# Far-field T5 bias in scaled copies of V, and both sub-heads in one step, in an encoder trunk

**Trace summary.** The page is one execution under the profiler, slowest core; times in us unless marked ns, Lnnn a source line. Parts: engine busy times, 40 slices in busy tenths (PEclk is TensorE's granted clock), DMA queues, the critical chain, the costliest instruction groups (busy, mean ns, idle before and its releaser), DMA issues.

```text
span 8819.0 us, 129536 instructions; the slowest of 8 cores (8788.7 to 8819.0 us)
## 1 busy us (share of the span) xinstructions
PE 6785.6 (77%) x38909; PEld 3155.0 (36%) x39456; DVE 5044.0 (57%) x7171; ACT 4348.8 (49%) x6991; POOL 799.2 (9%) x688
## 2 busy tenths in 40 slices
PE   4888875877679578887887888887888755779598
PEld 3776852333234332323232232323232222333244
DVE  3666642555511267676777767676877723556211
ACT  4333434333223557575766757575757734333233
POOL 1000013000033200000000000000000031000133
PEclk9999988998889789998999989998999887999799
DMA  3111034111243300000000000000000053111432
GB/s 104 36 41 44 33 102 162 54 53 52 86 139 122 110 18 1 16 1 16 1 11 6 1 16 1 16 1 15 1 8 1 1 174 111 50 52 33 157 115 94
DMA packets 264585, 452.71 MB, mean 51 GB/s; under 512 B 16352, under 2 KB 205024, under 8 KB 255712
## 3 DMA queue, kind: packets, MB, share of 16 engines
q1 hardware_dynamic: 263904, 444.38, 15.6%
HBM read 314.32 MB, written 130.02 MB: 50 GB/s over the span
## 4 chain that ended last, share of the span: by engine, by line
PE 46%; DVE 22%; issue 10%; ACT 9%; DMA 8%; POOL 4%; DVEq 1%; SPq 0%; ACTq 0%; POOLq 0%
PE p_pO L674 12%; PE p_pS L625 8%; PE p_pS L530 5%; DVE s_tmp L644 5%; PE p_pf L944 4%; DVE s_t L868 3%; DVE s_t L865 3%; ACT s_ge L872 3%; PE p_pS L545 2%; DMA s_aTb<-aT 2%; PE p_pSum L678 2%; DVE s_acc L686 2%; ACT s_PT L638 2%; DVE s_t L862 2%; POOL s_x L771 2%
## 5 line engine op out<-in xcount | busy, mean ns | idle before, releaser
L638 ACT ACTIVATE s_PT<-p_pS,s_t5c 128x512 bf16<-128x512 f32 x3360 | 2081.3, 687 | 533.3 <-DVE s_acc L686 393.8
L686 DVE TENSOR_TENSOR s_acc<-s_acc,s_PT 128x512 f32<-128x512 f32 x2944 | 2072.4, 704 | 401.9 <-ACT s_PT L638 81.7
L674 PE MATMUL p_pO<-s_PT,s_V 128*128 128x512 bf16 x4033 | 1612.0, 400 | 597.0 <-ACT s_PT L638 466.2
L625 PE MATMUL p_pS<-s_QT,s_KT 128*128 128x512 bf16 x3975 | 1591.8, 400 | 10.6 <-ACT s_PT L638 7.2
L674 PEld LDWEIGHTS p_pO<-s_PT,s_V 128*128 128x128 bf16 x4096 | 408.3, 100 | 2005.1 <-issue 1925.5
L845 PE MATMUL p_pg<-s_hT,s_wi 128*128 128x512 bf16 (+2 forms) x3072 | 697.3, 365 | 220.8 <-ACT s_gsb L853 147.2
L849 PE MATMUL p_pv<-s_hT,s_wi 128*128 128x510 bf16 (+1 forms) x3168 | 686.2, 357 | 166.9 <-DVE s_aTb L875 92.2
L944 PE MATMUL p_pf<-s_wout,s_aTb 128*128 128x512 bf16 x2752 | 637.0, 389 | 188.8 <-DMA s_aTb<-aT 89.9
L872 ACT ACTIVATE s_ge<-s_t,s_cb 128x510 f32<-128x510 f32 (+1 forms) x396 | 267.3, 675 | 1009.7 <-DVE s_t L868 1009.7
L318 DVE TENSOR_SCALAR s_stat<-s_stat 128x1 f32<-128x1 f32 x256 | 39.4, 154 | 972.8 <-ACT s_junk L364 972.8
L635 ACT ACTIVATE s_PT<-p_pS 128x512 bf16<-128x512 f32 x736 | 429.0, 596 | 303.4 <-PE p_pS L630 183.0
(11 more groups left out here) (110 smaller groups left out, 8924.3 us busy)
## 6 DMA issues: line engine op xcount, KB each, us to landing
xs<-s_x SPq DMA_DIRECT2D x96, 512.0 KB, 3.0
s_xr<-xs SPq DMA_DIRECT2D x96, 512.0 KB, 4.4
s_wst<-win SPq DMA_DIRECT2D x24, 1536.0 KB, 7.6
s_aTb<-aT SPq DMA_DIRECT2D x32, 1024.0 KB, 6.0
s_wst<-wqkv SPq DMA_DIRECT2D x48, 512.0 KB, 6.2
aT<-s_aTb SPq DMA_DIRECT2D x32, 765.0 KB, 5.4
s_wst<-wout SPq DMA_DIRECT2D x22, 1024.0 KB, 5.4
s_nst<-nab SPq DMA_DIRECT2D x16, 1344.0 KB, 6.7
```

Source lines behind the costliest of these rows:

```text
L625: c.op("pe", lambda e: e.matmul(ps.t[:], lhsT=KT.t[:, m, kc * 128:(kc + 1) * 128], rhs=QT.t[:, J * 512:(J + 1) * 512], start=True, stop=no ...
L638: c.op("act", lambda e: e.activation(out=pt.t[:], in_=ps.t[:], func=AF.Exp, bias=t5c.t[:, h, bi:bi + 1]), reads=[ps, t5c], writes=[pt])
L674: c.op("pe", lambda e: e.matmul(pO[m].t[:], lhsT=V.t[:, kc, :], rhs=pt.t[:], start=(kc == 0), stop=(kc == NT - 1)), reads=[V, pt], writes= ...
L686: c.op("dve", lambda e: e.tensor_tensor(out=ac.t[:], in0=ac.t[:], in1=pt.t[:], op=ALU.add), reads=[pt, ac], writes=[ac])
```

**Old kernel.**

| | us |
|---|---|
| median of 2 runs | 8894.3 (8820.34 to 8968.26) |
| the profiled execution | 8820.34 |
| its span on the slowest core | 8819.0 |
| PE busy in the span | 6785.6 (77%) |
| DVE busy | 5044.0 (57%) |
| ACT busy | 4348.8 (49%) |
| PE busy in the stretch 4000 to 4500 us | 405.50 of 500 |
| DVE busy in that stretch | 374.20 of 500 |
| ACT busy in that stretch | 330.90 of 500 |

**Task.**

```python
lam_full = exp(sum(lam[0] * lam[1])) - exp(sum(lam[2] * lam[3])) + lambda_init
# per head (8), sub-head m (2, of width 64), query block
bias = t5_table[t5_bucket(kpos[None, :] - qpos[:, None])]   # one value per head
s = einsum('bhmqd,bhmkd->bhmqk', qb, k) + bias[None, :, None]
a = softmax(s, axis=-1)
w = a[:, :, 0] - lam_full * a[:, :, 1]
o = einsum('bhqk,bhkd->bhqd', w, v)                          # v of width 128
o = rms_norm(o, subln_g) * (1.0 - lambda_init)
```

**Change tried.** The exp no longer gets the far bias. Three copies of V are kept, as they are and multiplied by the exp of either far bias, and far chunks use the copy of their side; the sums use ones scaled in the same way, or a multiply-add on VectorE. One step now covers both sub-heads: its scores lie in one PSUM tile of two banks, and one exp covers 1024 columns. The sums of every second chunk and of the last four go to matmuls. There are two score tiles in place of three, the look-ahead is one step in place of two, the closing of both sub-heads is no longer deferred, and the last normalisation matmul takes a score tile in place of a buffer of its own.

```diff
-        V = c.sb("V", [128, NT, 128], BF16)
+        V3 = c.sb("V3", [128, 3, NT, 128], BF16)
         sst = c.sb("sst", [128, 1152], F32, dma=True)
         strip = c.sb("strip", [128, 1152], BF16)
         t5c = c.sb("t5c", [128, 8, 2], F32, dma=True)
+        eb = c.sb("eb", [128, 8, 2], F32)
+        onesx = c.sb("onesx", [128, 2, 128], BF16)
...
-        PT = c.ring("PT", 4, [128, 512], BF16)
+        PT = c.ring("PT", 4, [128, 2, 512], BF16)
         OTh = c.ring("OTh", 2, [128, S], BF16, dma=True)
         tmp = c.ring("tmp", 10, [128, 512], F32)
-        accr = c.ring("acc", 4, [128, 512], F32)
-        SUM_PE_EVERY = 4
-        pS = c.ring("pS", 3, [128, 512], F32, psum=True)
+        accr = c.ring("acc", 3, [128, 2, 512], F32)
+        SUM_PE_EVERY = 2
+        pS = c.ring("pS", 2, [128, 2, 512], F32, psum=True)
         pO = [c.ps("pO%d" % a, [128, 512], F32) for a in range(2)]
         pSum = [c.ps("pSum%d" % a, [128, 512], F32) for a in range(2)]
-        pst = c.ps("pst", [128, 512], F32)
+        view = lambda p: p.t[:, 0, :]
...
+        c.op("act", lambda e: e.activation(out=eb.t[:], in_=t5c.t[:], func=AF.Exp), reads=[t5c], writes=[eb])
...
+            def v_evac(p, tb, h=h):
+                pv = view(p).rearrange("p (a b) -> p a b", a=4)
+                c.op("dve", lambda e: e.tensor_copy(out=V3.t[:, 0, tb * 4:(tb + 1) * 4, :], in_=pv), reads=[p], writes=[V3])
+                for side in range(2):
+                    c.op("act", lambda e, side=side: e.activation(out=V3.t[:, 1 + side, tb * 4:(tb + 1) * 4, :], in_=pv,
+                                                                  func=AF.Copy, scale=eb.t[:, h, side:side + 1]),
+                         reads=[p, eb], writes=[V3])
+            self.qkv_compute(wb, hT, QT, KT, None, pS, view=view, v_evac=v_evac)
...
+            for side in range(2):
+                c.op("dve", lambda e, side=side: e.tensor_scalar(out=onesx.t[:, side, :], in0=self.ones_b.t[:],
+                                                                 scalar1=eb.t[:, h, side:side + 1], scalar2=None, op0=ALU.mult),
+                     reads=[self.ones_b, eb], writes=[onesx])
...
-            steps = [(J, m, kc) for J in range(NB) for m in range(2) for kc in range(NT)]
+            steps = [(J, kc) for J in range(NB) for kc in range(NT)]
             state = {}
             tts = {}
             accs = {}
 
             def stage_a(s):
-                J, m, kc = steps[s]
-                pl, ph = 64 * m, 64 * m + 64
+                J, kc = steps[s]
                 off = kc * 128 - J * 512
                 near = -256 < off < 640
                 ps = pS.next()
-                c.op("pe", lambda e: e.matmul(
-                    ps.t[:], lhsT=KT.t[:, m, kc * 128:(kc + 1) * 128], rhs=QT.t[:, J * 512:(J + 1) * 512],
-                    start=True, stop=not near), reads=[KT, QT], writes=[ps], inc=not near)
+                for m in range(2):
+                    c.op("pe", lambda e, m=m: e.matmul(
+                        ps.t[:, m, :], lhsT=KT.t[:, m, kc * 128:(kc + 1) * 128], rhs=QT.t[:, J * 512:(J + 1) * 512],
+                        start=True, stop=not near), reads=[KT, QT], writes=[ps], inc=(m == 1 and not near))
                 if near:
                     u0 = 512 - off
-                    c.op("pe", lambda e: e.matmul(
-                        ps.t[:], lhsT=self.ident.t[:], rhs=strip.t[:, u0:u0 + 512], start=False, stop=True),
-                        reads=[self.ident, strip], writes=[ps])
+                    for m in range(2):
+                        c.op("pe", lambda e, m=m: e.matmul(
+                            ps.t[:, m, :], lhsT=self.ident.t[:], rhs=strip.t[:, u0:u0 + 512], start=False, stop=True),
+                            reads=[self.ident, strip], writes=[ps], inc=(m == 1))
                 pt = PT.next()
-                if near:
-                    c.op("act", lambda e: e.activation(out=pt.t[:], in_=ps.t[:], func=AF.Exp), reads=[ps], writes=[pt])
-                else:
-                    bi = 0 if off < 0 else 1
-                    c.op("act", lambda e: e.activation(out=pt.t[:], in_=ps.t[:], func=AF.Exp, bias=t5c.t[:, h, bi:bi + 1]),
-                         reads=[ps, t5c], writes=[pt])
-                state[s] = pt
+                c.op("act", lambda e: e.activation(out=pt.t[:].rearrange("p a b -> p (a b)"),
+                                                   in_=ps.t[:].rearrange("p a b -> p (a b)"), func=AF.Exp),
+                     reads=[ps], writes=[pt])
+                side = 0 if near else (1 if off < 0 else 2)
+                state[s] = (pt, side)
...
+                    pst = pS.next()
+                    c.op("pe", lambda e: e.matmul(pst.t[:, 0, :], lhsT=self.ones_f.t[:], rhs=sq.t[:], start=True, stop=True),
                          reads=[self.ones_f, sq], writes=[pst])
...
-            def stage_b(s, ot):
-                J, m, kc = steps[s]
-                pt = state.pop(s)
-                c.op("pe", lambda e: e.matmul(
-                    pO[m].t[:], lhsT=V.t[:, kc, :], rhs=pt.t[:], start=(kc == 0), stop=(kc == NT - 1)),
-                    reads=[V, pt], writes=[pO[m]], inc=(kc % SUM_PE_EVERY != 0))
-                if kc % SUM_PE_EVERY == 0:
-                    c.op("pe", lambda e: e.matmul(
-                        pSum[m].t[:], lhsT=self.ones_b.t[:], rhs=pt.t[:], start=(kc == 0), stop=False),
-                        reads=[self.ones_b, pt], writes=[pSum[m]])
+            def stage_b(s, ot, h=h):
+                J, kc = steps[s]
+                pt, side = state.pop(s)
+                pe_sum = (kc % SUM_PE_EVERY == 0) or kc >= NT - 4
+                for m in range(2):
+                    c.op("pe", lambda e, m=m: e.matmul(
+                        pO[m].t[:], lhsT=V3.t[:, side, kc, :], rhs=pt.t[:, m, :], start=(kc == 0), stop=(kc == NT - 1)),
+                        reads=[V3, pt], writes=[pO[m]], inc=(m == 1 and not pe_sum))
+                if pe_sum:
+                    lw = self.ones_b.t[:] if side == 0 else onesx.t[:, side - 1, :]
+                    for m in range(2):
+                        c.op("pe", lambda e, m=m: e.matmul(
+                            pSum[m].t[:], lhsT=lw, rhs=pt.t[:, m, :], start=(kc == 0), stop=False),
+                            reads=[self.ones_b, onesx, pt], writes=[pSum[m]], inc=(m == 1))
                 else:
-                    ac = accs[(J, m)] if (J, m) in accs else accs.setdefault((J, m), accr.next())
-                    if kc == 1:
-                        c.op("dve", lambda e: e.tensor_copy(out=ac.t[:], in_=pt.t[:]), reads=[pt], writes=[ac])
+                    first = (J not in accs)
+                    if first:
+                        accs[J] = accr.next()
+                    ac = accs[J]
+                    a2 = ac.t[:].rearrange("p a b -> p (a b)")
+                    p2 = pt.t[:].rearrange("p a b -> p (a b)")
+                    if first and side == 0:
+                        c.op("dve", lambda e: e.tensor_copy(out=a2, in_=p2), reads=[pt], writes=[ac])
+                    elif first:
+                        c.op("dve", lambda e: e.tensor_scalar(out=a2, in0=p2, scalar1=eb.t[:, h, side - 1:side], scalar2=None,
+                                                              op0=ALU.mult), reads=[pt, eb], writes=[ac])
+                    elif side == 0:
+                        c.op("dve", lambda e: e.tensor_tensor(out=a2, in0=a2, in1=p2, op=ALU.add), reads=[pt, ac], writes=[ac])
                     else:
-                        c.op("dve", lambda e: e.tensor_tensor(out=ac.t[:], in0=ac.t[:], in1=pt.t[:], op=ALU.add),
-                             reads=[pt, ac], writes=[ac])
+                        c.op("dve", lambda e: e.scalar_tensor_tensor(out=a2, in0=p2, scalar=eb.t[:, h, side - 1:side], in1=a2,
+                                                                     op0=ALU.mult, op1=ALU.add), reads=[pt, ac, eb], writes=[ac])
                 if kc == NT - 1:
-                    def fin_m(J=J, m=m):
-                        ac = accs.pop((J, m))
-                        c.op("pe", lambda e: e.matmul(pSum[m].t[:], lhsT=self.ones_f.t[:], rhs=ac.t[:], start=False, stop=True),
-                             reads=[self.ones_f, ac], writes=[pSum[m]])
-                        post_m(J, m)
-                        if m == 1:
-                            post_j(J, ot)
-                    deferred.append([3, fin_m])
+                    def fin_j(J=J):
+                        ac = accs.pop(J)
+                        for m in range(2):
+                            c.op("pe", lambda e, m=m: e.matmul(pSum[m].t[:], lhsT=self.ones_f.t[:], rhs=ac.t[:, m, :],
+                                                               start=False, stop=True),
+                                 reads=[self.ones_f, ac], writes=[pSum[m]])
+                            post_m(J, m)
+                        post_j(J, ot)
+                    fin_j()
 
```

(47 more changed lines are left out.)

**Outcome.** New time over old: 1.0337, so slower.

The changed kernel is slower. Over the runs with an undisturbed clock its time is 1.0337 times that of the kernel before (95% interval 1.0319 to 1.0355): the fastest run took 9111.68 us, the fastest of the kernel before 8816.29 us. The medians of all runs, 9338.68 us (13 runs, 9111.68 to 9580.61) and 8978.05 us (12 runs, 8816.29 to 9226.0), are higher because in many runs of both kernels the cores of a die had a lower granted TensorE clock (down to 0.80, where the others show 0.91 and 0.90); the ratio leaves these out. The profiled execution of the changed kernel took 9116.48 us, at a span of 9115.2 us and a clock of 0.908 to 0.910 on all cores.

The account below looks back on a forecast made before the run. The prediction took the exp-to-exp chain with one step of look-ahead, plus an undeferred block end, to bound dense attention: 59 us a block against 55, 4 us more 64 times, 256 us onto 8820, so 9080 us, range 8850 to 9300.

Parts of the forecast that it names:

- Worse is the end of a block: Dense attention, block end: both sub-heads finish undeferred, next PV waits 8.1 us for two reciprocals and two multiplies.
- three times about 1 us: Block end: closing matmul, end matmul borrowing a score buffer, and slowed clock after the stall, about 1 us each.
- the old reciprocals' cost: Kernel before, dense attention: each 3.36 us reciprocal backs VectorE up; a block is about 55 us, exps 64 x 0.687 = 44.
- the chains alone: Sixteen chains a block, 2.9 us for two pairs, with near-diagonal bias matmuls 48 us, against 44 before the reciprocals' cost.
- The strongest way to the other side: Dense attention: scores run ahead, ScalarE alone paces, block 32 x 1.06 + 9 or 43 us, about 8050 us; faster by over 2%: 0.22.

**Why the prediction was right and where it was wrong.**

**The direction and the size of the loss were right.** The forecast was a block of 59 us in place of 55, so 4 us more for each of 64 blocks, 256 us over the profiled execution of the kernel before, or about 9080 us. The traces have 58.2 in place of 54.4 us for a block inside a head. The fastest runs are 295 us apart (9111.68 against 8816.29 us), a ratio of 1.0337 (1.0319 to 1.0355): 228 us from the blocks, about 65 us from the projections, which the forecast did not have.

**The main cause is the order of TensorE's queue with a look-ahead of one step.** The forecast said that two score tiles and one step of look-ahead make a chain, from the exp of a step through its matmul with V (PV), its sum matmuls and the scores of two steps on to the exp of those scores, of 2.9 us for two steps. The chain is there in the trace at 2.77 us, with the exp at 1.02 where 1.06 was taken and the two hand-overs at 0.15 us each where 0.39 together was taken. ScalarE works 1.94 us of it and TensorE needs 2.16 us, so neither engine is full. It is shown by a run with the look-ahead at two and all else as changed, so with two score tiles still: the period fell to 2.16 us and the time by 461 us, to 8651.11 us, where the kernel before took 8810.57 us on the same chip. (Of its runs one other, at a lower granted clock, took 8753.40 us; the ratio to the kernel before is 0.9859, with an interval of 0.9714 to 1.0004, so the gain over that kernel is not certain, the one over the changed kernel is.) A run with fewer sum matmuls and correspondingly more adds on VectorE took 8971.80 us, 140 us less than the changed kernel: shortening the chain helps even when it gives VectorE 504 us more work. The whole of the expected gain, 482 us less exp time on ScalarE (2510.3 to 2028.2 us) and 1018 us less of VectorE's busy time (5044.0 to 4026.0 us), went into waits, while the whole kernel became longer. Nor is folding the bias into V what costs the time: the kernel before with the fold alone took 1.0052 of its time (0.9987 to 1.0117).

**The step that failed as a cause is "Worse is the end of a block".** The stall was foretold rightly as a sight: two reciprocals and two products in a row, 8.1 us after the closing matmuls; the trace has them from 4347.64 to 4355.85 us, 8.2 us, and ScalarE waits 8.45 us there. The sentence makes the stall the larger part of the loss, and the runs show next to none of the loss in it. TensorE stops as long as before: 3.12 and 3.68 us in a row once a block, where the kernel before stopped 3.35 us at the end of either sub-head (110 stops of 2.5 to 5 us with 374 us in all, 112 with 409 us before; only the stop at the end of each of the eight heads grew, by 3.2 us). With every reciprocal replaced by a copy the changed kernel took 403 us less, but the kernel before took 438 us less, and the difference between the two kernels stayed, at 335 us. The old, deferred close paid for the same 3.36 us twice a block, as VectorE's backlog, for which ScalarE stood still. And with the stall itself taken away, by copying the output and sum tiles out of PSUM first, the time fell by 97 us only, since the reciprocals then held up VectorE's adds and the four exp tiles ran full (ScalarE waited 4.82 us for VectorE in that run). The forecast's own sum says the same as the runs, against its words: it has 8.1 us and three times about 1 us for the new end, 11 us, and 55 less 44, also 11 us, for the old reciprocals' cost; its 4 us a block are the chains alone, 48 against 44 us.

**A term was missing: the projections.** The forecast took some 48 us a head for both kernels. The two further copies of V are made by ScalarE one after the other, behind VectorE's copy, and the score tile they read is one of two in place of three. Each of 64 projection steps takes 6.25 us in place of 5.24, 65 us in all. The kernel before with the fold alone, which makes the same copies with three tiles, kept 5.24 us.

**The time itself, 9080 us with a range to 9300, was placed on the level of one profiled execution, and that step failed.** The median of the changed kernel's 13 runs is 9338.68 us, outside the range, while its four fastest lie at 9111.68 to 9123.92. The kernel before had already shown 8820.34 and 8968.26 us, and the forecast added its 256 us to the lower one: "so about 9080 us from the 8820 of the profiled execution". Over 12 runs the median of the kernel before is 8978.05 us. Of the 259 us between 9080 and the median measured, 158 are this level, about 40 the size of the loss (295 in place of 256 us), and about 65 that the changed kernel's median lies 227 us above its fastest run where that of the kernel before lies 162 us above its own. A median over runs needed the spread of the kernel before in it. That the fastest runs came within 40 us of 9080 owes something to luck too: the chain was taken too long by 0.14 us for two steps, and the projections were left out.

**The strongest way to the other side was the right one to name.** The forecast put it as scores running so far ahead that ScalarE alone sets the pace, with 8050 us. They don't run ahead in the changed kernel. In the run with the look-ahead at two, where they do, the pace is set by TensorE's ten matmuls (2.16 us for two steps), not by ScalarE, and the stall at the block's end stays; so the time is 8651, not 8050 us.

That a reciprocal is so dear on VectorE, 3.36 us where a product of the same 512 columns takes 0.69, is in line with the Trainium skill, "VectorE: DVE Perf Modes", section "First, the fixed hardware budget", which tells of an iterative divide with a repeat count of 8; the trace shows a factor of 4.9 between whole instructions.

What stays open: batching the sub-heads was not run without the fold, the deferred close was not put back into the changed kernel, and the look-ahead of two was not run together with another remedy. Of the look-ahead's 461 us, 550 were expected, and of the fewer sum matmuls' 140 us, 193; both runs have a lower granted clock (0.899 to 0.902) than the changed kernel (0.908 to 0.910), but what the clock cost was not separated. How much of the surplus saved with the reciprocals (62 us in one kernel, 97 us in the other over the 341) is clock was not separated.

**What to carry to other kernels.**

When a loop passes a tile from TensorE to ScalarE and back, write down the chain from the end of one exp to the start of the exp that reuses its tile, in the order in which TensorE's queue holds the matmuls; if it is longer than the busiest engine's work in the same period, less work on the other engines buys nothing. With only two tiles, issue the matmuls that refill a free tile ahead of those that use up the last result: here one constant was worth 461 us. Before a stall is booked as new, ask what the same instruction cost before: a long operation on a shared engine can cost as much as backlog as it does as a visible stop.

**What the runs showed of the hardware that was not expected.**

In a stop of TensorE made of two waits of 3.12 and 3.68 us the granted clock fell to 0.50, and it stayed there for the first 3.6 us of work behind the stop; a single wait of 3.35 us, in the kernel before, was followed by 3.4 us at 0.50. Waits of 0.46 us every 2.77 us left it at 1.00.

One Exp of 512 columns on ScalarE with a bias operand takes 687 ns by its record where the one without takes 597, and the difference is there in a stream too. With the operand the closest starts in a row are 0.57 us apart (in the kernel before), without it 0.48 to 0.49 us (in the one with the fold alone). Longer rows hide this: 13 exps with the operand start 0.62 us apart in the mean and 8 without it 0.56, because every third or fourth starts only some 0.70 us after the one before it. So the fold does give ScalarE back 0.09 us an exp, and still the kernel with it was not faster.
